# Expert weights in 19 equal units of 1 MB in order of use, with releases by halves, the residual and the output gain moved into accumulators and slot rows

### Which function is being tuned?

```python
# first block: 32 experts, 2 of them per token
h = h + hierarchical_moe(rms_norm(h, norm2_g[i]), ...)      # hb = silu(xb @ w_gate[e]) * (xb @ w_up[e]); hb @ w_down[e]
gate = jax.nn.sigmoid(rms_norm(h, ple_norm_g[i]) @ ple_gate_w[i])
h = h + gate * (p[i] @ ple_proj_w[i])
...
# second block: 64 experts, 8 of them per token, and a shared expert
x = x + g1 * (merged @ w_out[l])
h2 = rms_norm_2(x, norm2_g[l]) * (1 + sc2) + sh2
x = x + g2 * moe_ffn(h2, ...)        # routed: silu(g) * u * gate, then w_down;  plus shared: (silu(sg) * su) @ w_sh_down
```

### What was edited?

Both expert stages take one pool of 19 units of 1 MB: the 12 halves of the ring, the two halves of `gu7`, the four slots of `dring`, and `x_tm`. A gate/up matrix is two pieces, "lo" (k 0 to 3) and "hi" (k 4 to 7), a down matrix one. `place_pieces` lists all pieces in the order in which the rounds read them (lo of the four, hi of the four, down of the four, group after group), gives the first 18 (second stage) or 19 (first) their fixed units, and every later piece the unit that is released first; SP issues them in that order (`moe_sp`). L468 is now two halves with a wait for four pieces before each, and the first half has its own semaphore (`a_half`, `b_half`), on which the units of lo pieces come free. In the first stage gate and up of a piece are two DMAs of 512 KB with 4 KB per partition; in the second, a piece is one DMA with 8 KB per partition.

In the first stage `x_tm` becomes a unit once the residual is in the accumulators. In the second ScalarE copies x into the accumulators (before the router's sigmoid), the shared down matrix is loaded into `x_tm` and multiplied there by g2 on VectorE, each round's down result is multiplied by slot weight and g2 in one VectorE instruction (both halves; ScalarE's L308 goes for this stage), and the end only copies the accumulators out, one tile on ScalarE and one on VectorE. The shared expert's products use banks 6 and 7. Loads behind the first stage wait for the last piece in their slot instead of `a_acc`.

```diff
+UNIT = HALF * 512
+UNITS = 2 * GU_SLOTS + DOWN_SLOTS + 1
+def place_pieces(m):
+    m.pieces = [(kind, s) for _, kind, s in sorted((first_round(m, s), kind, s) for s in range(m.E) for kind in range(3))]
...
+    for piece in m.pieces[m.at_once:]:
+        old = min(held, key=lambda x: released(m, x))
+        held.remove(old)
+        held.append(piece)
+        m.unit[piece], m.after[piece] = m.unit[old], old
...
+def done_with(m, piece):
+    if piece == SHARED:
+        return ("sh_d", 1)
+    kind, s = piece
+    r = last_round(m, s)
+    return (m.p + ("half", "gu", "down")[kind], 2 * (r + 1) if kind == DOWN else r + 1)
...
-    sp.wait_ge(ev(m.p + "order"), 1)
-    load_gu_pair(RING + 1)
-    for i in range(1, m.NQ):
-        at_once = m.R[i - 1] == 1 or i - 1 in m.whole
-        load_down(PER * i)
-        load_down(PER * i + 1)
...
+    if m.at_once == UNITS:
+        sp.wait_ge(ev("h2_ready"), TT)
+        sp.wait_ge(ev("rstd2"), TT)
+        sp.wait_ge(ev("resid"), 1)
+        load_first_rest(sp, m, ev, (UNITS - 1,))
+    for n in range(m.at_once, 3 * m.E):
...
+        name, value = done_with(m, m.after[kind, s])
+        sp.wait_ge(ev(name), value)
+        load_piece(sp, m, ev, kind, s, e)
...
-        for name, value in gu_here:
-            pe.wait_ge(ev(name), value)
-        for k in range(KC):
...
-        last.then_inc(ev(m.p + "gu"), 1)
+        for half in range(2):
+            for name, value in gu_here[half]:
+                pe.wait_ge(ev(name), value)
+            for k in range(HALF * half, HALF * half + HALF):
...
+            last.then_inc(ev(m.p + ("half", "gu")[half]), 1)
...
-        dve.wait_ge(ev(m.p + "ya"), g + 1)
+        if m.columns is None:
+            dve.wait_ge(ev(m.p + "ya"), g + 1)
+        else:
+            dve.wait_ge(ev(m.p + "down"), g * 2 + 1)
+            dve.scalar_tensor_tensor(m.ys[:, 0:512], ps[:, BD, :], m.sc[:, 1:2], m.columns[:, 0:512], ALU.mult, ALU.mult)
+            dve.drain()
...
-                for i in [L_PROJ] + L_PLE + L_A[0:1]:
+                for i in [L_PROJ] + L_PLE + L_A[0:3]:
                     load(sp, i)
                 sp.wait_ge(ev("a_acc"), 1)
-                for i in L_A[1:3]:
-                    load(sp, i)
...
+                for t in range(TT):
+                    for n in range(2):
+                        act.copy(ps[:, ACC + 2 * t + n, :], x_tm[:, t, n * 512:(n + 1) * 512])
+                act.drain().then_inc(ev("seeded"), 1)
...
+                for n in range(2):
+                    act.wait_ge(ev("b_quarter"), 2 * n + 1)
+                    act.copy(out_tm[:, 0, n * 512:(n + 1) * 512], ps[:, ACC + n, :]).then_inc(ev("out0_ready"), 1)
...
+                    dve.wait_ge(ev("sd_in"), 32)
+                    for k in range(2):
+                        dve.tensor_tensor(sh_down[k], sh_down[k], g2row[:], ALU.mult)
+                    dve.drain().then_inc(ev("sd_gated"), 1)
                 moe_dve(dve, m2, ev, ps, shared_hidden)
...
-                        last = dve.tensor_tensor(out_tm[:, t, half], ps[:, 2 * t + n, :], g2row[:, half], ALU.mult)
...
-                    dve.tensor_tensor(out_tm[:, 1, half], out_tm[:, 1, half], x_tm[:, 1, half], ALU.add).then_inc(
-                        ev("out1_ready"), 1)
+                    dve.tensor_copy(out_tm[:, 1, n * 512:(n + 1) * 512], ps[:, ACC + 2 + n, :]).then_inc(ev("out1_ready"), 1)
```

More of the change, by code:

```diff
@@ L112, in fixed_expert, with last_round @@
     return at ^ m.turn
-def read_by(m, s):
+def last_round(m, s):
     i = s // PER
[L118 to L127, removed]
+    return m.begin[i] + (1 if s % PER < 2 and i not in m.whole else m.R[i]) - 1
@@ new lines, in first_round @@
+def first_round(m, s):
+    i = s // PER
+    return m.begin[i] + (1 if i in m.halves and s % PER >= 2 else 0)
+def place_pieces(m):
+    m.pieces = [(kind, s) for _, kind, s in sorted((first_round(m, s), kind, s) for s in range(m.E) for kind in range(3))]
+    m.unit, m.after, m.landed = {}, {}, {}
+    rest = iter(range(2 * RING, UNITS))
+    for kind, s in m.pieces[:m.at_once]:
+        if kind == DOWN:
+            m.unit[kind, s] = 2 * GU_SLOTS + s
+        elif s < RING:
+            m.unit[kind, s] = 2 * m.ring_slot(s) + kind
+    for piece in m.pieces[:m.at_once]:
+        if piece not in m.unit:
+            m.unit[piece] = next(unit for unit in rest if unit not in m.unit.values())
+    held = list(m.pieces[:m.at_once])
+    if m.at_once < UNITS:
+        held.append(SHARED)
+        m.unit[SHARED] = UNITS - 1
+    for piece in m.pieces[m.at_once:]:
[3 more added lines that the diff above has]
+        m.unit[piece], m.after[piece] = m.unit[old], old
+    m.last = {m.unit[x]: x for x in held}
+    for kind, s in m.pieces:
+        unit = m.unit[kind, s]
+        m.unit_total[unit] += 16 if kind == DOWN else m.gu_inc
+        m.landed[kind, s] = m.unit_total[unit]
@@ L130, in load_first_down, with load_first_pair, load_first_rest @@
+def load_first_pair(sp, m, ev, s):
+    slot = m.ring_slot(s)
+    if m.before[slot]:
+        sp.wait_ge(ev(m.before[slot][0]), m.before[slot][1])
+    for kind in range(2):
+        load_piece(sp, m, ev, kind, s, fixed_expert(m, place(s)))
+def load_first_rest(sp, m, ev, units):
+    for kind, s in m.pieces[:m.at_once]:
+        if m.unit[kind, s] in units:
+            load_piece(sp, m, ev, kind, s, fixed_expert(m, place(s)))
 def load_first_down(sp, m, ev, s):
-    e = fixed_expert(m, place(s))
@@ L133, in load_first_down @@
-    sp.dma_start(m.dring[:, s, :], m.w_down[e:e + 1].rearrange("o (p k) n -> p (o k n)", p=P)).then_inc(ev(f"w_in_d{s}"), 16)
+    load_piece(sp, m, ev, DOWN, s, fixed_expert(m, place(s)))
 def moe_sp(sp, m, ev):
[L138 to L161, removed]
@@ L2031, in _ @@
                 moe_pool(pool, m2, ev)
-                for n in range(2):
-                    half = slice(n * 512, (n + 1) * 512)
-                    pool.wait_ge(ev("out_gated"), n + 1)
-                    pool.tensor_tensor(out_tm[:, 0, half], out_tm[:, 0, half], x_tm[:, 0, half], ALU.add).then_inc(
-                        ev("out0_ready"), 1)
             @second.scalar
```

227 lines of the change are left out of this document (132 added, 95 removed).

### What did one profiled run look like?

One profiled execution on the slowest core, in us unless ns is written; L12 is line 12 of the kernel. 1 busy time (PEld: TensorE's weight loads), 2 busy tenths in 40 slices (PEclk: granted clock), 3 DMA queues, 4 the chain that ended last, 5 costly groups with the idle time before them and its releaser, 6 DMA issues.

```text
span 1312.5 us, 21097 instructions
## 1 busy us (share of the span) xinstructions
PE 1143.3 (87%) x7581; PEld 625.5 (48%) x7581; DVE 573.8 (44%) x1640; ACT 244.0 (19%) x510; POOL 33.6 (3%) x174
## 2 busy tenths in 40 slices
PE   6899999975566978999988998996999989979997
PEld 4656645442222537844444446652444434445444
DVE  3555446331111223999766527433233333323334
ACT  2023322110000322010245213010111111111111
POOL 1001100000000000000110001000000000000000
PEclk9999798997778997999999998998999989999989
DMA  9996844999999951364331536679989999999995
GB/s 328 381 357 217 320 175 185 377 391 421 421 421 421 376 198 40 129 214 170 129 129 65 207 138 225 257 323 427 422 336 422 424 409 429 425 417 424 426 409 205
DMA packets 87309, 399.97 MB, mean 305 GB/s; under 512 B 10646, under 2 KB 19352, under 8 KB 58544
## 3 DMA queue, kind: packets, MB, share of 16 engines
q1 hardware_dynamic: 86272, 398.15, 76.3%
q10 hardware_dynamic: 816, 0.52, 0.2%
q0 software_dynamic: 128, 0.03, 0.0%
HBM read 397.60 MB, written 1.07 MB: 304 GB/s over the span
## 4 chain that ended last, share of the span: by engine, by line
PE 47%; DMA 9%; DVE 2%; ACT 1%; SPq 1%; issue 1%; ACTq 1%; DVEq 0%
PE ps L2420 17%; PE ps L468 10%; PE ps L501 8%; DMA big<-in_w_exp_down 7%; PE ps L427 4%; PE ps L2456 3%; PE ps L440 2%; DMA ring<-in_w_exp_gu 2%; SPq L139 1%; SPq L144 1%; PE ps L417 0%; PE ps L487 0%; ACTq L1014 0%; DVE big L2216 0%; DVE big L2214 0%
## 5 line engine op out<-in xcount | busy, mean ns | idle before, releaser
L468 PE MATMUL ps<-ring,big 128*32 128x512 f32 x1936 | 259.5, 616 | 66.3 <-DMA ring<-in_w_up 45.5
L468 PEld LDWEIGHTS ps<-ring,big 128*32 128x32 f32 x1936 | 75.7, 114 | 204.3 <-issue 204.2
L501 PE MATMUL ps<-big 128*32 128x512 f32 x1120 | 142.1, 653 | 33.3 <-DMA big<-in_w_exp_down 26.0
L2420 PE MATMUL ps<-ring,big 128*128 128x512 f32 x320 | 139.7, 599 | 1.4 <-ACTq L1006 0.9
L468 PE MATMUL ps<-big 128*32 128x512 f32 x304 | 121.3, 624 | 0.0
L427 PEld LDWEIGHTS ps<-big 128*128 128x128 bf16 x1776 | 104.3, 98 | 30.0 <-issue 27.7
L427 PE MATMUL ps<-big 128*128 128x128 bf16 x1776 | 113.5, 219 | 1.4 <-ACT big L287 1.4
L2202 DVE SCALAR_TENSOR_TENSOR big<-big 128x256 f32<-128x256 f32 x240 | 105.7, 481 | 9.3 <-issue 0.4
L2420 PEld LDWEIGHTS ps<-ring,big 128*128 128x128 f32 x320 | 61.3, 192 | 78.0 <-issue 76.1
L501 PEld LDWEIGHTS ps<-big 128*32 128x32 f32 x1120 | 38.1, 118 | 109.9 <-issue 107.6
L287 ACT COPY big<-ps 128x512 f32<-128x512 f32 x74 | 43.4, 586 | 181.6 <-PE ps L427 181.6
(11 more groups left out here) (488 smaller groups left out, 1204.6 us busy)
## 6 DMA issues: line engine op xcount, KB each, us to landing
ring<-in_w_exp_gu SPq DMA_DIRECT2D x55, 2048.0 KB, 17.5
big<-in_w_exp_down SPq DMA_DIRECT2D x64, 1024.0 KB, 13.1
big<-in_w_down SPq DMA_DIRECT2D x32, 1024.0 KB, 18.1
ring<-in_w_in SPq DMA_DIRECT2D x15, 2048.0 KB, 8.3
ring<-in_w_gate SPq DMA_DIRECT2D x28, 1024.0 KB, 18.4
ring<-in_w_up SPq DMA_DIRECT2D x28, 1024.0 KB, 20.5
ring<-in_w_ada SPq DMA_DIRECT2D x12, 2048.0 KB, 17.0
big<-in_w_exp_gu SPq DMA_DIRECT2D x9, 2048.0 KB, 18.3
```

The lines of the kernel that those rows point to most:

```text
L468: last = pe.matmul(ps[rows, BG, :], m.xsT[:, k, rows], m.gu(gu[j], k), start=(k == 0), stop=(k == KC - 1), skip_group_check=True)
L501: last = pe.matmul(ps[rows, BD + n, :], m.hidT[:, k, rows], m.dring[:, down[j], k * D + n * 512:k * D + n * 512 + 512], start=(k == 0), st ...
L2420: last = pe.matmul(bank, lhs(k), rhs(k), start=(k == 0 and start), stop=(k == kk - 1))
```

### How long did it take before?

| | |
|---|---|
| median of 3 runs | 1314.68 us (1311.88 to 1319.07) |
| profiled execution | span 1312.5 us; no other time of this execution is recorded |
| busy: PE / DVE / ACT / POOL | 1143.3 / 573.8 / 244.0 / 33.6 us |
| loaded from HBM | 397.6 MB, 304 GB/s over the span |
| first expert stage, first L468 to last L501 | 220 to 438 us |
| second expert stage, first L468 to last L501 | 833 to 1301 us |

### What was expected?

The prediction took weight loads to bound both expert stages, closely in the second. Gains of 10.5 (first stage), 18.5 (second) and 3.4 us (tail) made 32.4: time 1282 us, with 1270 to 1302 for 8 in 10 runs.

### What happened to the run time?

New time over old: 0.984, so faster.

The changed kernel takes 1293.37 us in the median of four runs (1288.68 to 1296.95), the kernel before 1314.2 in four (1311.88 to 1319.07): a ratio of 0.984, with a 95% interval of 0.9805 to 0.9873, so 17 to 26 us gained. Forecast were 1282 us and a gain of 32: the time lies inside the range for 8 in 10 runs, and above the forecast's own 1276 to 1290. The sign was right, and that both stages gain; three terms of the sum were too large and one was missing, and the missing one is a stall that no row of the forecast had looked at.

The account below looks back on a forecast made before the run.

Parts of the forecast that it names:

- First stage: 10.5 forecast: First expert stage: earlier loads, less rate loss, and less work behind the last byte end it 10.5 us earlier.
- the half release: First stage: the first unit comes free at half of the first gate/up products, 3.5 us earlier.
- The two losses after the start: First stage: two stretches of loads below 421 GB/s, losing 1.7 and 4.9 us, were both to go.
- the term of the smaller rows: First stage: 4 KB rows at an estimated 408 GB/s were to lose 3.9 us over 49 gate/up pieces.
- the downs come last: End of first stage: with downs last in the queue, only 3.64 us of down products follow the last byte.
- No other edit touches 438 to 828: Between the stages: no gain or loss forecast; the later gate weights stay hidden with some 6 us to spare.
- Second stage: 18.5 forecast: Second expert stage: loads run full at 421 GB/s but for two idle spots; downs end 18.5 us earlier.
- Tail: 3.4 forecast: After the last combine: only a copy of 512 columns follows, gaining 3.4 us.
- stalls that move: Rival: the pool runs empty elsewhere, keeping some load stalls, 1298 us; chance 0.15 together with only the tail's gain left.
- Kept cold: Rival: the second wait in a round leaves TensorE's gate/up products at 1.2 GHz; 1318 us, chance 0.04.
- Rates: Rival: smaller rows load at 384 GB/s in the first stage and 408 in the second; 1307 us, chance 0.11.
- the edits costed at nothing: Moved `ys` half, shared-matrix gating, ScalarE's accumulator copies and TensorE's added wait were all to be hidden, costing nothing.

Follow-up runs that it names:

- e7: Changed kernel with first-stage gate/up pieces cut by matrix (gate, up; 8 KB rows) instead of by half of the contraction; 1291.42 us in one run.
- e8: Changed kernel with the down matrices of the last group of four queued ahead of its gate/up pieces in both stages; span 1306.6 us.
- e10: Changed kernel with both first-stage pieces cut by matrix and TensorE's branch moved ahead of the last round; median 1284.52 us, 0.977 of before.
- e1: Changed kernel with 96 TensorE instructions added in four first-stage rounds, to move the code behind them; span 1287.4 us.
- e9: Changed kernel with TensorE's branch past the extra rounds moved ahead of the last fixed round in both stages; median 1288.35 us, 0.98 of before.
- e4: Changed kernel with one wait for both halves of the gate/up weights ahead of the first half's products; span 1294.0 us.
- e2: Changed kernel with 256 TensorE instructions added in four first-stage rounds, to move the code behind them; span 1289.2 us.
- e11: Kernel with pieces cut by matrix and the early branch, each first-stage gate/up piece as two DMAs of 64 partitions; span 1416.3 us.

### Why was the prediction right and where it was wrong?

**First stage: 10.5 forecast, 5.6 measured.** The parts that free loads earlier are worth what they were said to be or more: `x_tm` 4.0 for 2.5, the half release 3.4 for 3.5. The two losses after the start, 6.6 us together, fall to 1.3 (406 and 395 GB/s), but 240 to 250, which had 421 before, now loses 1.6. Wrong is the term of the smaller rows: 3.9 us, from a straight line between packets of 2 and 8 KB, where e7 gives 6.2. The line did give the steady rate (408 estimated for 4 KB alone, 409 measured at 305 to 315); it left out the dips, such as 352 GB/s at 240 to 250. That the downs come last was right in kind (e8: 8.8 us if they don't), but they ended 212.2 us after the stage's first product and not 207.3. Without its rate loss the stage gains 11.8 us (e7), where my own terms without it say 14.4; 2.0 of the 2.6 between are what e7 still loses at 250 to 264 (361 GB/s), a loss that I had let go as a whole.

**Between the stages: nothing forecast, 4.6 measured.** "No other edit touches 438 to 828" was wrong in its effect. The change moved TensorE's code, and the branch behind the first stage, which missed before (2.68 us, and then products at 1.12 and 3.28 us where 0.65 and 2.09 are the times at full clock), hits after (0.23 us). e7 and e10 bear this out: where that branch misses by 5.99 us the stretch takes 396.7 us, and with the branch moved 392.1. Up to the gate weights' products, the stretch gives 3.3 of the 4.6 us: these products start 13.9 us after the last down without waiting, where it was 17.2, so the forecast that these weights stay hidden held. The other 1.3 us I can't place.

**Second stage: 18.5 forecast, 14.6 measured.** The mechanism is as told: full loads but for one idle spot, no wait for downs in mid stage (26.0 us of them before). The size is off in the last byte, put 443.2 us after the stage's first product; in e1 and e9 the downs wait for it until 450.1, 6.9 us later. (In the changed kernel itself TensorE comes to these downs another 0.3 us later, behind hi products at a clock of 0.50, and has nothing to wait for.) In the windows: 420 for 421 GB/s is 1.1 us, the loads come up to speed some 1.7 us after SP's issue at 816.38, and the uneven end costs (0.41 + 0.42 + 0.59) x 2 us or about 3; the idle spot took 3.5 us where I had 4.6. That makes 4.7 of the 6.9. The 420 GB/s also count the code, which the sum had left out: from SP's issue to the end of the loads, 816.38 to 1271, the two queues of instructions moved 0.62 MB beside the weights' 186.66, another 1.5 us (packets, MB, share):

```profile
q1 hardware_dynamic: 25632, 186.66, 99.0%
q8 instruction: 33, 0.54, 0.5%
q14 instruction: 10, 0.08, 0.0%
```

In e1 hardly a byte moves after 1274.5 (16 GB/s in the half us that follows, then none), and the downs start at 1275.63: some 0.6 us from the last byte to the first product. Given back was 2.9 us: the last downs ran at full clock, 3.64 us for the 6.55 that I took.

**Tail: 3.4 forecast, 0.7 lost.** The edit does give 3.0 (11.1 to 8.1 us in e1); the branch that now misses takes 3.6 of it back and the `combine` behind it starts at the low clock (0.50 granted from 1281 to 1282; 3.67 us for 2.33). So one stall stood behind the first stage before and stands behind the second after: 3.3 us won there, 3.6 lost here. I had a rival named stalls that move, but sought the stalls in the loads.

**The rivals.** *Kept cold* falls with e4: the hi products of the last round do run at a clock of 0.50 (6.24 us), but without the second wait both stages are longer. *Rates* was half right in the first stage only. No run undoes the edits costed at nothing, so that they cost nothing isn't shown.

**The sum and the median.** Three terms were 12.9 us too large together (4.9, 3.9 and 4.1), and 4.6 us between the stages came unforeseen: that the stages' sum misses by 8 us and no more is in part luck. 24 us by the stages against 21 in the medians: the difference is smaller than what the start of the first stage moves by, which came between 216.8 and 227.3 us in the profiles, while the stages repeat. Over eleven runs of before and six of e9 the medians differ by 27.05 us, the sums of the stage lengths by 26.8.

### What carries over to other kernels?

Where a runtime branch skips a long body of code (over 300 instructions here), look for an idle "issue" right behind it: what it costs depends on where the code lies, so any edit ahead of it can bring it or take it away; move the branch to where its engine waits anyway. Cut a matrix into pieces so that the rows of the transfer stay long, even if the products then come in smaller ones (6.2 us here, be it by the rows or by the number of DMAs). Compare profiles by the lengths of stages and not by spans, and end a load-bound stage in the order in which least work is left behind the last byte.

### What did the runs show of the hardware?

- A branch past a body of over 300 instructions cost TensorE nothing to 0.3 us in some kernels and 1.2 (e8) to 6.0 us (e7) in others; e1 and e2 show for one of these places that it goes with where the code lies.
- With gate/up weights as DMAs of 64 partitions by 8 KB the first stage's loads moved 273 GB/s at full share of the DMA engines (e11), with DMAs of 128 partitions by 8 KB 420 (e7).
- The sixteen DMA engines don't end a long queue of loads together: their share fell from 0.95 to 0.41 over some 6 us at the end, about 3 us of full rate lost.
- A large part of the spread between executions lies ahead of the stages, and goes with the clock there. One stretch in the profile of after:

```profile
165.00:170.00 5.00, 4.58 (x11) 2.19 (x12) 2.61 (x7) 0.34 (x1) 0.00 (x0) 1.00 0.19 76
```

and of e1, with the first stage starting 4.9 us later:

```profile
165.00:170.00 5.00, 3.69 (x12) 2.40 (x12) 3.79 (x12) 2.58 (x9) 0.00 (x0) 0.50 0.29 116
```
